# Twelve chunk buffers instead of six in a first expert mixture, and masked copies of half the width in a later recurrence

**Profiler page.** One profiled execution on the slowest core, in us unless ns is written; L12 is line 12 of the kernel. 1 busy time (PEld: TensorE's weight loads), 2 busy tenths in 40 slices (PEclk: granted clock), 3 DMA queues, 4 the chain that ended last, 5 costly groups with the idle time before them and its releaser, 6 DMA issues.

```text
span 2608.0 us, 37642 instructions
## 1 busy us (share of the span) xinstructions
PE 2436.6 (93%) x15604; PEld 1528.7 (59%) x15605; DVE 557.1 (21%) x1176; ACT 430.2 (16%) x821; POOL 35.1 (1%) x28
## 2 busy tenths in 40 slices
PE   7998989999999888999999999999998897777998
PEld 5787778888787765444444444454445546464544
DVE  2234221001234223000100100010004324812222
ACT  2223201001123213100100110010002134221101
POOL 0001000000001100000000000000000000000000
PEclk8999899999999989999999999999998998888999
DMA  8335353443335453999899899989994113646996
GB/s 335 129 135 205 138 205 127 160 147 129 133 126 189 185 226 134 391 386 386 328 390 387 350 370 392 384 326 384 387 388 160 49 49 118 221 169 275 422 422 282
DMA packets 92010, 659.79 MB, mean 253 GB/s; under 512 B 10112, under 2 KB 11520, under 8 KB 12288
## 3 DMA queue, kind: packets, MB, share of 16 engines
q1 hardware_dynamic: 88704, 642.82, 63.6%
q10 hardware_dynamic: 3200, 15.38, 1.5%
HBM read 657.11 MB, written 1.05 MB: 252 GB/s over the span
## 4 chain that ended last, share of the span: by engine, by line
PE 86%; DVE 6%; DMA 3%; ACT 3%; issue 2%; SPq 0%; DVEq 0%; ACTq 0%
PE bank L437 84%; DMA ring<-stream_dram 2%; PE bank L2380 1%; DVE arena L3499 1%; DVE arena L3443 1%; PE bank L2386 0%; DVE arena L704 0%; DMA hT<-pos_dram 0%; DVE xT L819 0%; PE bank L1123 0%; ACT L799 0%; ACT arena L796 0%; PE bank L1682 0%; ACT arena L799 0%; DVE arena L3343 0%
## 5 line engine op out<-in xcount | busy, mean ns | idle before, releaser
L437 PE MATMUL bank<-ring,arena 128*64 128x512 f32 (+2 forms) x5328 | 971.0, 523 | 8.9 <-DVE weight L2875 3.3
L437 PEld LDWEIGHTS bank<-ring,arena 128*64 128x64 f32 (+1 forms) x5328 | 395.5, 137 | 570.1 <-issue 514.0
L437 PE MATMUL bank<-hT,ring 128*128 128x256 f32 (+1 forms) x2432 | 591.0, 404 | 19.6 <-ACT hT L729 10.7
L437 PEld LDWEIGHTS bank<-hT,ring 128*128 128x128 f32 x2432 | 470.5, 194 | 128.1 <-issue 66.5
L437 PE MATMUL bank<-arena 64*64 64x64 f32 (+7 forms) x5232 | 411.6, 283 | 45.2 <-DVE arena L3499 17.2
L437 PEld LDWEIGHTS bank<-arena 64*64 64x64 f32 (+4 forms) x5232 | 324.1, 159 | 159.2 <-issue 94.5
L437 PE MATMUL bank<-arena,ring 128*128 128x256 f32 (+3 forms) x944 | 206.3, 380 | 1.7 <-issue 1.7
L437 PEld LDWEIGHTS bank<-arena,ring 128*128 128x128 f32 (+3 forms) x944 | 171.5, 184 | 34.0 <-issue 4.6
L2427 DVE TENSOR_TENSOR arena<-arena,bank 128x512 f32<-128x512 f32 x28 | 19.3, 688 | 764.2 <-PE bank L437 764.2
L437 PE MATMUL bank<-ring,hT 128*32 128x512 f32 x576 | 82.2, 674 | 20.8 <-ACT hT L622 13.0
L437 PE MATMUL bank<-arena,const 128*128 128x256 f32 (+4 forms) x240 | 68.8, 439 | 34.4 <-ACT arena L682 10.9
(11 more groups left out here) (369 smaller groups left out, 1115.3 us busy)
## 6 DMA issues: line engine op xcount, KB each, us to landing
ring<-stream_dram SPq DMA_DIRECT2D x570, 1024.0 KB, 7.1
arena<-stream_dram SPq DMA_DIRECT2D x42, 1024.0 KB, 13.8
arena<-stream_dram ACTq DMA_DIRECT2D x6, 1024.0 KB, 9.8
arena<-late_dram ACTq DMA_DIRECT2D x1, 2432.0 KB, 8.5
const<-const_dram ACTq DMA_DIRECT2D x1, 1664.0 KB, 12.2
xT<-x_dram ACTq DMA_DIRECT2D x1, 1024.0 KB, 14.8
hT<-ctx_dram ACTq DMA_DIRECT2D x1, 1024.0 KB, 5.8
late<-late_dram ACTq DMA_DIRECT2D x1, 1024.0 KB, 7.6
```

Source lines behind the costliest of these rows:

```text
L437: return nc.tensor.matmul(out, lhsT, rhs, start=start, stop=stop)
```

**Starting point.**

| what | value |
|---|---|
| time, median of 3 (lowest to highest) | 2605.07 us (2603.19 to 2607.16) |
| the profiled execution's own time, and its span | 2609.9 us, 2608.0 us |
| mean granted TensorE clock | 0.964 of full speed |
| busy share of the span: PE, PEld, DVE, ACT, POOL | 93%, 59%, 21%, 16%, 1% |
| chain that ended last, by engine | PE 86%, DVE 6%, DMA 3%, ACT 3%, issue 2% |
| DMA rate in slices 17 to 30 of 40 (first mixture) | 326 to 392 GB/s, PEclk 9 of 10 |
| DMA rate in slices 38 and 39 (second mixture) | 422 GB/s |
| DMA rate in slices 11 to 16 (ahead of the first mixture) | 126 to 226 GB/s |
| median us from issue to landing of a chunk, 1100:1950 | 7.5 us |
| the same, 2370:2560, ring and `more` | 14.9 us and 13.2 us |

**Reference program.**

```python
def moe_ffn(h, router_w, router_b, w_gate, w_up, w_down):
    ...
    gp = gp / jnp.sum(gp, axis=-1, keepdims=True)
    combine = jnp.sum(jax.nn.one_hot(idx, N_EXPERTS_2, dtype=jnp.float32) * gp[..., None], axis=1)
    out = jnp.zeros(h.shape, jnp.float32)
    for e in range(N_EXPERTS_2):
        he = (jax.nn.silu(h @ w_gate[e]) * (h @ w_up[e])) @ w_down[e]
        out = out + combine[:, e:e + 1] * he.astype(jnp.float32)
    return out.astype(h.dtype)
```

```python
def hgrn2_bidir(q, v, dirs, s0_fwd, s0_bwd):
    (k_f, g_f), (k_b, g_b) = dirs
    s_f, o_f = gla_chunk_scan(q, k_f, v, g_f, s0_fwd)
    flip = lambda t: t[:, ::-1]
    s_b, o_b = gla_chunk_scan(flip(q), flip(k_b), flip(v), flip(g_b), s0_bwd)
    return s_f, s_b, o_f + flip(o_b)
```

**Modification.** The first mixture takes chunks 6 to 11 of each turn from `more`, as the second does. ScalarE's queue issues the first six loads into `more` ahead of the output projection of the second layer, and the sync engine the rest. The ring's counts are shifted by the 28 turns (`BLOCKS_1`) in which it is filled once and not twice. The overflow branch restores `more` after either mixture. Two scratch tensors move out of the region of `more`. In `put` the masked copy covers only the half of each pair of blocks of columns in which the level's mask can be set: 256 instead of 512 elements in each of 128 partitions.

```diff
--- before.py
+++ after.py
@@ -279,7 +279,9 @@
 MOE2_CH = E2 * 3 * F2 // GROUP
 STREAM_CH = ALIGN_0 + PAD_1 + MOE1_CH + BLOCK2_CH + PAD_2 + MOE2_CH
 assert STREAM_CH % RING == 0
+FIRST_AT = ALIGN_0 + PAD_1
 LAST_AT = STREAM_CH - MOE2_CH
+BLOCKS_1 = MOE1_CH // (2 * RING)
 
 
 def stream(i):
@@ -375,7 +377,7 @@
         ctx_at = signal("context_in")
         pos_at = signal("positions_in")
         more_in = [signal(f"more_chunks_in{n}") for n in range(RING)]
-        again_in = signal("chunks_in_again")
+        again_in = [signal(f"chunks_in_again{n}") for n in range(2)]
         gain_at = signal("final_gain_in")
         out_at = signal("out_written")
         pe_done = signal("pe_done")
@@ -451,24 +453,38 @@
         def _(sp):
             for n in range(RING):
                 sp.dma_start(ring[:, n, :], stream_in[n]).then_inc(chunk_in[n].handle, 16)
-            with sp.Fori(1, LAST_AT // RING + 1) as again:
+            def ask(n, used_at, at):
+
+                sp.wait_ge(used.handle, used_at)
+                src = stream_in[bass.ds(at, 1), :, :].rearrange("a p n -> (a p) n")
+                dst, landed = (ring, chunk_in[n]) if n < RING else (more, more_in[n - RING])
+                sp.dma_start(dst[:, n % RING, :], src).then_inc(landed.handle, 16)
+
+            with sp.Fori(1, FIRST_AT // RING + 1) as again:
                 for n in range(RING):
-
-                    sp.wait_ge(used.handle, (again - 1) * RING + n + 1)
-                    src = stream_in[bass.ds(again * RING + n, 1), :, :].rearrange("a p n -> (a p) n")
-                    sp.dma_start(ring[:, n, :], src).then_inc(chunk_in[n].handle, 16)
+                    ask(n, (again - 1) * RING + n + 1, again * RING + n)
+
+            with sp.Fori(1, BLOCKS_1) as i:
+                for n in range(2 * RING):
+                    ask(n, (i - 1) * 12 + (FIRST_AT + n + 1), i * 12 + (FIRST_AT + n))
+
+            at = FIRST_AT + MOE1_CH
+            for n in range(RING):
+                sp.wait_ge(used.handle, at - 2 * RING + n + 1)
+                sp.dma_start(ring[:, n, :], stream_in[at + n]).then_inc(chunk_in[n].handle, 16)
+            with sp.Fori(at // RING + 1, LAST_AT // RING + 1) as again:
+                for n in range(RING):
+                    ask(n, (again - 1) * RING + n + 1, again * RING + n)
 
             with sp.Fori(1, E2 // 2) as p:
                 for n in range(2 * RING):
-                    sp.wait_ge(used.handle, (p - 1) * 12 + (LAST_AT + n + 1))
-                    src = stream_in[bass.ds(p * 12 + (LAST_AT + n), 1), :, :].rearrange("a p n -> (a p) n")
-                    dst, landed = (ring, chunk_in[n]) if n < RING else (more, more_in[n - RING])
-                    sp.dma_start(dst[:, n % RING, :], src).then_inc(landed.handle, 16)
+                    ask(n, (p - 1) * 12 + (LAST_AT + n + 1), p * 12 + (LAST_AT + n))
 
         def take(pe):
 
             n = used.count
-            pe.wait_ge(chunk_in[n % RING].handle, 16 * (n // RING + 1))
+            times = n // RING + 1 - (BLOCKS_1 if n >= FIRST_AT + MOE1_CH else 0)
+            pe.wait_ge(chunk_in[n % RING].handle, 16 * times)
             return ring[:, n % RING, :]
 
         def skip(n):
@@ -966,7 +982,7 @@
             if l == 1:
                 context_squares()
             f = mods[:, 2 * l + 1, :]
-            return norm(xT[:, :, :], hT[:, :, 0:S], V(f"norm_ffn{l}"), f[:, 0:8], f[:, 8:16], at=R0)
+            return norm(xT[:, :, :], hT[:, :, 0:S], V(f"norm_ffn{l}"), f[:, 0:8], f[:, 8:16], at=0)
 
         def rwkv(l, flow):
             r, k, v_, wa, pg = SH[:, 0:4, :], SH[:, 4:8, :], SH[:, 8:12, :], SH[:, 12, :], SH[:, 13, :]
@@ -1729,7 +1745,7 @@
 
 
         CTX = hT[:, :, S:2 * S]
-        ctx_sq, ctx_rs = carve(R0 + 4096, [KD, S]), carve(R0 + 4096 + 2048, [S])
+        ctx_sq, ctx_rs = carve(2304, [KD, S]), carve(4352, [S])
         ctx_sums, ctx_whole = [], []
 
         def context_in():
@@ -1740,6 +1756,10 @@
                 a.wait_ge(*used.all())
                 a.dma_start(CTX, ctx_in).then_inc(*ctx_at.next(16))
                 a.dma_start(late[:, :], late_in[:, 0:LATE_AT["oddC"][0]]).then_inc(*pos_at.next(16))
+                a.wait_ge(*dve_done.all())
+                a.wait_ge(*evac.all())
+                for n in range(RING):
+                    load_more(a, FIRST_AT, n, more_in[n])
 
         def context_squares():
 
@@ -2149,6 +2169,7 @@
         hidT = flat(gT)[:, 0:512].rearrange("p (j s) -> p j s", j=4)
         splitT = flat(gT)[:, 512:768].rearrange("p (c s) -> p c s", c=2)
         ring_flat = ring[:, :, :].rearrange("p r n -> p (r n)")
+        more_flat = more.rearrange("p r n -> p (r n)")
 
         def field(n, P):
 
@@ -2332,13 +2353,17 @@
 
             def pe_block(pe, p, i, x, first, stop):
                 def chunk(n):
-                    pe.wait_ge(chunk_in[n % RING].handle,
-                               (i * 2 + (at["used"] // RING + n // RING + 1)) * 16)
-                    return ring[:, n % RING, :]
+                    if n >= RING:
+
+                        pe.wait_ge(more_in[n - RING].handle, (i + 1) * 16)
+                        return more[:, n - RING, :]
+                    pe.wait_ge(chunk_in[n].handle, (i + (at["used"] // RING + 1)) * 16)
+                    return ring[:, n, :]
 
                 def larger_of(n, cols):
 
-                    return ring_flat[:, bass.ds(x * CHUNK_COLS + (n % RING * CHUNK_COLS + cols), 512)]
+                    flat_ = ring_flat if n < RING else more_flat
+                    return flat_[:, bass.ds(x * CHUNK_COLS + (n % RING * CHUNK_COLS + cols), 512)]
                 for m in range(2):
                     if m == 0:
 
@@ -2451,7 +2476,7 @@
             def _(a):
                 gathered_out(a, 0)
                 aside[1](a)
-            overflow(P, 2, NB, stream_at, flag_at[0], gate)
+            overflow(P, 2, NB, stream_at, flag_at[0], gate, 1, again_in[0])
 
             @block.vector
             def _(v):
@@ -2642,9 +2667,9 @@
                 def chunk(n):
                     if n >= RING:
 
-                        pe.wait_ge(more_in[n - RING].handle, (p + 1) * 16)
+                        pe.wait_ge(more_in[n - RING].handle, (p + (BLOCKS_1 + 1)) * 16)
                         return more[:, n - RING, :]
-                    pe.wait_ge(chunk_in[n].handle, (p + (at["used"] // RING + 1)) * 16)
+                    pe.wait_ge(chunk_in[n].handle, (p + (at["used"] // RING + 1 - BLOCKS_1)) * 16)
                     return ring[:, n, :]
 
                 pe.wait_ge(xg_at.handle, p + (at["xg"] + 1))
@@ -2737,7 +2762,7 @@
             @block.scalar
             def _(a):
                 gathered_out(a, 0)
-            overflow(P, 2, 1, stream_at, flag_at[0], gate, True)
+            overflow(P, 2, 1, stream_at, flag_at[0], gate, BLOCKS_1 + 1, again_in[1])
 
             @block.vector
             def _(v):
@@ -2769,10 +2794,10 @@
                 s.next(n)
             return [(accd.handle, accd.count - 3 + n // 2) for n in range(KD)]
 
-        def load_more(a, n, landed):
-            return a.dma_start(more[:, n, :], stream_in[LAST_AT + RING + n]).then_inc(landed.handle, 16)
-
-        def overflow(R, J, P, stream_at, flag_at, gate, restore=False):
+        def load_more(a, at, n, landed):
+            return a.dma_start(more[:, n, :], stream_in[at + RING + n]).then_inc(landed.handle, 16)
+
+        def overflow(R, J, P, stream_at, flag_at, gate, times, again_in):
 
 
 
@@ -2801,9 +2826,8 @@
                 a.wait_ge(*flag_at)
                 any_over = a.value_load(flag[0:1, 0:1])
                 with a.If(any_over != 0):
-                    if restore:
-                        for n in range(RING):
-                            a.wait_ge(more_in[n].handle, 16)
+                    for n in range(RING):
+                        a.wait_ge(more_in[n].handle, 16 * times)
                     with a.Fori(0, R) as e:
                         for j in range(J):
                             with a.Fori(0, P) as p:
@@ -2816,11 +2840,9 @@
                                         .then_inc(f_in.handle, 16)
                                 pair_of(1, a, r)
 
-                    if restore:
-
-                        a.wait_ge(f_acc.handle, R * J * P + 1)
-                        for n in range(RING):
-                            load_more(a, n, again_in)
+                    a.wait_ge(f_acc.handle, R * J * P + 1)
+                    for n in range(RING):
+                        load_more(a, stream_at, n, again_in)
                     a.wait_ge(f_weight.handle, R * J + 2)
                     for s in (f_in, f_used, f_silu, f_gated, f_acc, f_turned):
                         a.sem_clear(s.handle)
@@ -2842,8 +2864,7 @@
                             last = turn(b2[f // 2][:, f % 2, t * 128:t * 128 + 128], src, ident)
                     last.then_inc(f_turned.handle, 1)
                     pe.wait_ge(f_turned.handle, 2)
-                    if restore:
```

(15 more changed lines are left out.)

**Predicted.** The prediction took TensorE to bound the first mixture and VectorE the recurrence, and summed 2605.1 - 2.7 - 7 = 2595.4 us, range 2591 to 2601 us.

**Outcome.** Run time stayed within half a per cent, down by 0.48%.

| what | before | after |
|---|---|---|
| median (lowest to highest) | 2605.32 us (2603.19 to 2607.16), 6 executions | 2594.64 us (2587.38 to 2598.85), 6 executions |
| ratio, 95% interval | | 0.9952 (0.9937 to 0.9966) |
| span of the profiled execution | 2608.0 us | 2585.6 us |
| mean granted TensorE clock | 0.964 | 0.971 |

The kernel became faster by 0.5%, and 2595.4 us had been predicted. The ratio says 12.5 us, the medians 10.7 us. The profiled execution of after is the shortest of its six, so the difference of the two spans, 22.4 us, is no measure of the change. It has to be taken apart first.

A forecast was written before the change was run, and what follows sets the result against it.

The forecast's parts named there:

- That TensorE paces the mixture and twelve buffers remove the load waits: First mixture: TensorE sets the pace, about 32.1 us per turn of 12 chunks; twelve buffers can remove its ring waits only.
- The size of that term, 2.7 us: First mixture: all of TensorE's waits for the ring sum to 2.7 us in 7 waits, taken as the gain.
- That twelve buffers remove the waits because 422 GB/s can be drawn and 392 GB/s are needed: First mixture: 12.58 MB in 32.1 us needs 392 GB/s; the second mixture draws 422 GB/s with twelve buffers.
- That VectorE paces the recurrence and the narrower copies count nearly in full, 7 us: Recurrence: VectorE sets the pace; 13 masked steps shed 0.55 us each, almost all of it counting, for 7 us.
- this weakness as a side case: Recurrence: finely strided halves cost as much per element as twice the width, leaving only 2.7 us, at 2602 us.
- a step fell from 3.56 to 3.0 us: Recurrence: VectorE's step falls from 3.56 to 3.0 us, just meeting TensorE's need of about 3.0 us a step.
- That the change acts in two places only: Whole kernel: two places are touched, the first mixture, gaining 2.7 us, and the recurrence, gaining 7 us.
- the strongest way to a slower kernel, longer turns under fuller load traffic: First mixture: each of 28 turns 0.6 us longer, costing 17 us, giving about 2615 us; chance of slower 0.05.
- The six early loads: Ahead of the first mixture: six added loads, in a stretch drawing 126 to 226 GB/s with ScalarE idle, cost nothing.

**Why the prediction was right, and which of its steps were not.**

The forecast was 2595.4 us, and 2594.64 us was measured. The main cause of the gain is twofold, and each part was measured with the other taken away. With twelve chunk buffers alone the kernel took 0.9982 of the time before (4.7 us less), and the first mixture fell from 929.0 to 923.4 us because no ring load came late any more. With the narrower masked copies alone it took 0.9973 (7.0 us less): 4.1 us came off the recurrence and 3.4 us off the code behind it. The two together give 11.7 us; the whole change measured 12.5 us by its ratio and 10.7 us by the medians.

**That TensorE paces the mixture and twelve buffers remove the load waits: right.** In the changed kernel the turns of the mixture away from the pairs' edges last 32.08 us (one lasts 32.20 us), and the chain has no load in it. What matters is how far a load runs ahead of its use. With twelve buffers, but each load held back until it led its use by only six chunks, the mixture took 931.9 us; with a lead of eight it took 923.4 us in one execution, as with twelve. A ring load takes a median of 7.5 us to land (4.7 to 10.6 us), and chunks are handed back in pairs, 5.3 us of matmuls apart, so a lead of six leaves about two pairs of matmuls, 10.7 us as an estimate from these rows, to hide up to 10.6 us. Before a load starts another 0.7 us pass: in the fourth pair of experts of the kernel before, the chain went from TensorE's matmuls at 1765.13 us over a load of 10.13 us to its next ones at 1776.10 us, 11.0 us in all, 0.3 us too many.

**The size of that term, 2.7 us: too small.** It was read from the table of waits. The mixture itself was longer by 5.6 us in the profile of before (929.0 against 923.4 us), and by 3.3 us in the kernel with the copies alone, whose table shows 0.6 us. In the kernel with twelve buffers and a lead of six it was longer by 8.4 us against 3.6 us in the table. The loss differs from execution to execution, and the table has half of it or less. The fourth pair of experts shows this: one turn of it took 33.02 us before and 32.20 us after, which is 0.82 us, where the two waits in that turn are put at 0.31 and 0.18 us:

```profile
1754.55 15.68 PE L437 MATMUL bank<-ring,arena 128*64 128x512 f32 x80
...
1770.54 5.38 PE L437 MATMUL bank<-ring,arena 128*64 128x512 f32 x32 [0.31 <-DMA ring<-stream_dram]
...
1776.10 10.54 PE L437 MATMUL bank<-ring,arena 128*64 128x512 f32 x64 [0.18 <-DMA ring<-stream_dram]
```

The Trainium skill, Perfetto Trace Analysis, section "Tensor Engine Instruction (MATMUL, LD_WEIGHTS)", says that the end of a matmul in a profile is computed, from the instruction's size and a delay of SBUF, and not observed. This trace fits that, with 0.82 us of lost time against 0.49 us of idle time shown; that the computed ends are the reason for the difference is not shown by a run. A stage limited by TensorE is measured from start to start.

**That twelve buffers remove the waits because 422 GB/s can be drawn and 392 GB/s are needed: the waits went, but the rate was not what had been short.** The 422 GB/s were those of the second mixture. The four pairs of experts ran at different margins before (us of the window; busy us and count of each engine; PEclk; DMA share; GB/s):

```profile
1281.80:1518.10 236.30, 236.30 (x1345) 101.90 (x1346) 15.89 (x40) 26.04 (x49) 0.00 (x0) 1.00 0.95 373
...
1754.60:1961.20 206.60, 204.50 (x1141) 87.46 (x1140) 6.66 (x12) 12.38 (x32) 0.00 (x0) 1.00 0.99 385
```

The second pair lost nothing with six buffers, at 0.95 of the DMA engines' time; the fourth lost 3.5 us, with the engines busy for 0.99 of it. Over the whole stage the changed kernel draws 376 GB/s, less than the 392 GB/s of a single turn, because each pair of experts has 11 to 12 us at its edges besides its seven turns. The lead bridges the stretches in which a load is late. Why the fourth pair lost most in that execution stays open; in the profile of the kernel with the copies alone it lost 0.8 us, and the second pair, at 1.2 us, the most.

**That VectorE paces the recurrence and the narrower copies count nearly in full, 7 us: too large for the stage.** The recurrence took 82.0 us before and 82.1 us with the buffers alone, and 77.9 to 78.0 us in the four profiles with narrower copies. Two steps of the sum failed. First, the halving works only where a half is a run of at least 4 floats. The rows of single copies (ns min/median/max, first and last start) show level 1 against level 4 in the second direction:

```profile
L3469 DVE COPY_PREDICATED arena<-const,bank x1: 745/745/745, 2227.2 to 2227.2; 128x256 f32<-128x256 int32 x1
...
L3469 DVE COPY_PREDICATED arena<-const,bank x1: 419/419/419, 2234.1 to 2234.1; 128x256 f32<-128x256 int32 x1
```

A copy of 512 contiguous elements took 722 ns. So 256 elements in runs of 1 take 745 ns, as long as twice the number, and those in runs of 2 take 725 to 779 ns. Three of the 13 masked steps, at levels 1 and 2, gain nothing; ten shed 1.34 - 0.77 = 0.57 us, 5.7 us in all. The prediction had named this weakness as a side case and had not taken it into the sum, which let all 13 steps shed 0.55 us. Where the copies did get narrower, a step fell from 3.56 to 3.0 us, as forecast.

The Trainium skill, Vector Engine (DVE) Microarchitecture Reference, section "Measured stream behaviour on trn2", gives a port the full rate for streams in SBUF that come in runs of at least two adjacent 4-byte words on an 8-byte boundary, and less for single ones. This trace agrees for runs of 1 and not for runs of 2, which took 725 ns or more here; the masked copies read one of their operands from PSUM, and for them the measurement decides.

Second, TensorE's clock took back about 1.7 us. Around the end of TensorE's longest idle time in this stage (5.4 us with wide copies, 4.8 us with narrow ones) the granted clock is 0.50, the 1.2 GHz level, for about 6.8 us, with wide copies and with narrow ones alike, and it falls while TensorE still stands idle. What differs is how much of these 6.8 us falls on work. With wide copies TensorE starts again 3.3 us after the clock has fallen and works for 3.5 us at the low level; with narrow ones it starts after 0.9 us and works for 5.9 us. The windows of the kernel with the buffers alone (first two rows) and of the one with the copies alone (last two rows) read, the idle part and then the working part (granted clock third from the right):

```profile
2224.50:2227.90 3.40, 0.00 (x0) 0.00 (x0) 3.37 (x5) 1.19 (x3) 0.00 (x0) 0.52 0.66 265
2227.90:2231.40 3.50, 3.46 (x16) 1.98 (x16) 3.50 (x6) 1.66 (x4) 0.00 (x0) 0.50 0.00 0
```

```profile
2227.50:2228.40 0.90, 0.00 (x0) 0.00 (x0) 0.90 (x3) 0.90 (x3) 0.00 (x0) 0.51 0.42 173
2228.40:2234.30 5.90, 5.83 (x25) 3.94 (x26) 5.90 (x10) 2.94 (x6) 0.00 (x0) 0.50 0.17 22
```

With narrow copies the second direction's first product, for level 1, falls into the low clock and takes 3.00 us instead of 2.05 us, and VectorE waits 1.0 us for it. The product under the identity mask at the stage's end takes 3.79 us, all of it at 0.50, where it took 3.04 us. Together that is 1.7 to 1.8 us, which is the difference between 5.7 us and the 4.0 to 4.1 us measured, within 0.2 us.

**That the change acts in two places only: wrong, in the kernel's favour.** From the start of the copy under the identity mask, which closes the recurrence, to the end, the kernel took 330.5 us before and 330.3 us with the buffers alone; it took 327.1 to 327.2 us in the four profiles with narrow copies. The instructions there are the same, but the granted clock is not: its mean over the whole stretch is 0.93 in the profile of before and with the buffers alone, and 0.95 in all four with narrow copies. These windows, of 8 and 11 us, cover the routing and the first products of the second mixture; the first two are of before, the other two of after:

```profile
2339.50:2347.50 8.00, 6.49 (x31) 5.35 (x32) 4.09 (x12) 3.88 (x10) 0.00 (x0) 0.57 0.00 0
...
2358.50:2369.50 11.00, 7.56 (x36) 6.50 (x38) 4.54 (x26) 2.37 (x3) 0.00 (x0) 0.66 0.41 171
```

```profile
2320.40:2328.40 8.00, 5.77 (x36) 4.80 (x36) 4.90 (x13) 4.57 (x11) 0.00 (x0) 0.79 0.00 0
...
2339.40:2350.40 11.00, 8.47 (x48) 6.36 (x50) 3.54 (x21) 2.37 (x3) 0.00 (x0) 0.87 0.33 134
```

At the same distance behind the recurrence the granted clock is 0.79 instead of 0.57 and 0.87 instead of 0.66. Two groups of matmuls there, again before and then after, are shorter by 0.80 and 1.44 us, 2.2 of the 3.2 us between these two profiles:

```profile
2359.37 6.07 PE L437 MATMUL bank<-arena 128*128 128x128 f32 x32 [2.25 <-DVE arena L2566]
2368.01 11.96 PE L437 MATMUL bank<-ring,arena 128*64 128x512 f32 x48 [2.57 <-issue]
```

```profile
2339.24 5.27 PE L439 MATMUL bank<-arena 128*128 128x128 f32 x32 [2.25 <-DVE arena L2591]
2347.05 10.52 PE L439 MATMUL bank<-ring,arena 128*64 128x512 f32 x48 [2.53 <-issue]
```

That this goes with the copies is shown by four profiles against two; that the shorter recurrence shifts the phases of the clock is the reading of these windows, and no run moved the phases by themselves.

**That the strongest way to a slower kernel, longer turns under fuller load traffic, would not come: right.** With twelve buffers the turns took 32.08 us, with a median of 7.7 to 7.8 us from issue to landing. The six early loads of ScalarE's queue took a median of 18.5 us to land and held nothing up that the table of waits shows: TensorE's waits for loads ahead of the mixture sum to 12.3 to 13.1 us in the four profiles with them and to 12.6 us in the two without.

So the sum came out well partly by luck, as one term too large, one too small and one missing made up for each other. In place of 2.7 + 7 us stand 3.3 to 5.6 us in the mixture, 4.0 us in the recurrence and 3.3 us behind it: 10.6 to 12.9 us against 9.7 us, where the medians give 10.7 us and the ratio 12.5 us.

**What to carry to other kernels.**

Where TensorE sets the pace, take what a late load costs from the length of one turn, start to start, against an undisturbed turn; the table of waits showed 0.6 to 3.6 us where 3.3 to 8.4 us were lost. Ask how many buffers of lead are wanted before doubling them: a lead of eight chunks did here, in one execution, what twelve did, and six did not. Before narrowing a masked copy on VectorE look at the runs that are left: half the elements took as long as all of them in runs of 1 or 2 floats, and 0.42 us instead of 0.72 us in runs of 4 or more. And when a stage with idle times of TensorE gets shorter, look at the granted clock behind it before crediting or blaming the code there.

**What the runs showed of the hardware that had not been expected.**

- A masked copy from PSUM of 256 floats in each partition took 0.42 us in runs of 4 or more and 0.73 to 0.78 us in runs of 1 or 2; one of 512 contiguous floats took 0.72 us.
- Shortening a stage of 82 us by 4 us left a stretch at the 1.2 GHz level inside it about 6.8 us long, but TensorE worked for 5.9 us of it instead of 3.5 us; and the granted clock 60 to 90 us later rose from 0.57 and 0.66 to 0.79 and 0.87. If the 3.3 us behind the stage are all the clock's, its net effect was 1.6 us in the kernel's favour (3.3 - 1.7 us).
- The stretch ahead of the mixture took from 1022.4 to 1032.2 us in six profiles, and from 1022.4 to 1031.0 us in the four of them in which its code is the same, so single profiles differ there by nearly as much as this whole change gained; the lengths of the same stage in the same code agree within 0.2 us (recurrence 77.9 to 78.0 us, mixture without load waits 923.4 us).
